# Another order of the work of three engines in the attention rounds of a fused two-block transformer kernel

### What does this kernel compute?

```python
def hybrid_layer(x, mem, ...):
    hn = rms_norm(x, g_mix)                       # 256 tokens x 1024
    q_d, k_d, v_d, q_b, k_b, v_b, q_m = split(hn @ w_in)
    q_d, k_d = rms_norm(split_heads(q_d, 6), qg_dil), rms_norm(split_heads(k_d, 6), kg_dil)
    o_dil = dilated_mixture(q_d, k_d, split_heads(v_d, 6), sl_dil)
    q_b, k_b = rms_norm(split_heads(q_b, 6), qg_moba), rms_norm(split_heads(k_b, 6), kg_moba)
    o_moba = moba_attention(q_b, k_b, split_heads(v_b, 6), sl_moba)
    k_m, v_m = split(rms_norm(mem, g_memtok) @ w_mem_kv)
    q_m, k_m = rms_norm(split_heads(q_m, 4), qg_mem), rms_norm(split_heads(k_m, 4), kg_mem)
    o_mem = memory_attention(q_m, k_m, split_heads(v_m, 4))
    y = concatenate([rms_norm(merge_heads(o_dil), og_dil), rms_norm(merge_heads(o_moba), og_moba),
                     rms_norm(merge_heads(o_mem), og_mem)]) @ w_out
    x = x + y
    return x + peer_ffn(rms_norm(x, g_ffn), w_peer_q, sub1, sub2, peer_u, peer_v)

# in each of the two later layers
    u = rms_norm_2(x, g_ffn[l]) * (1 + sc_f) + sh_f
    h = jax.nn.silu(u @ w_ffn_gate[l]) * (u @ w_ffn_up[l])
    x = x + gt_f * (h @ w_ffn_down[l])
```

### What was edited?

In the attention rounds it (1) spreads the fillers of TensorE over three places in a round instead of two and moves the square sum of the second group behind the last filler, (2) puts ScalarE's copy of a turned head ahead of the exponentials, puts the keeping of the memory values into round 6, and the root of the second group behind the rounds, (3) lets VectorE normalise a pair's second head at the start of the next round, put a low part between the two maxima, and norm the last two pairs of queries and keys before the rounds, and (4) moves the modulation rows to later rounds. In the feed-forward part ScalarE writes the high parts of the normed input one step earlier, behind the SiLU.

```diff
--- before.py
+++ after.py
@@ -154,11 +154,12 @@
 M_OUT1, L_MIX = 8, 32
 PAIRS1 = HEADS1 // 2
 GROUP_PAIRS = ((0, 1, 2), (3, 4, 5), (6, 7))
-VALUE_HALVES = {0: (4, 5, 6), 1: (7, 8, 9), 2: (10, 11, 12), 3: (13, 14, 15)}
-FILL = {1: ((("dil", 4), ("dil", 5), ("dil", 6)), (("dil", 7),)),
-        2: ((("moba", 0), ("moba", 1)), (("moba", 2),)), 3: ((("moba", 3), ("moba", 4)), (("moba", 5),)),
-        4: ((("moba", 6), ("moba", 7)), ()), 5: ((("mem", 0), ("mem", 1)), (("mem", 2), ("mem", 3))),
-        6: ((("mem", 4), ("mem", 5)), (("mem", 6), ("mem", 7)))}
+VALUE_HALVES = {0: ((4,), (5, 6)), 1: ((7,), (8, 9)), 2: ((10,), (11, 12)), 3: ((13,), (14, 15))}
+FILL = {0: ((("dil", 0), ("dil", 1), ("dil", 2), ("dil", 3)), (), ()),
+        1: ((("dil", 4),), (("dil", 5),), (("dil", 6), ("dil", 7))),
+        2: ((), (("moba", 0), ("moba", 1)), (("moba", 2),)), 3: ((), (("moba", 3), ("moba", 4)), (("moba", 5),)),
+        4: ((), (("moba", 6),), (("moba", 7),)), 5: ((), (("mem", 0), ("mem", 1)), (("mem", 2), ("mem", 3))),
+        6: ((), (("mem", 4), ("mem", 5)), (("mem", 6), ("mem", 7)))}
 FILL_MIX = {7: (0, 1), 8: (2, 3)}
 
 
@@ -910,29 +911,26 @@
                     pair_scores(p)
                 if p == 0:
                     pair_sum(7)
-                    for c in range(4):
-                        project_values("dil", c)
-                    continue
                 if p >= 2:
                     if p - 2 in (0, 3, 6):
                         pe.wait_ge(tile_out, {0: T_V, 3: T_VM, 6: T_MEM_V}[p - 2] + 2)
                     pair_values_early(p - 2)
-                if p > PAIRS1:
-                    continue
+                fills = FILL.get(p, ((), (), ()))
                 if p == 7:
                     pe.wait_ge(tile_out, T_PQ)
-                if p == PAIRS1:
+                if p == 8:
                     pe.wait_ge(score_read, 16)
-                for n in range(2):
-                    turn(2 * p - 2 + n)
-                    if (p, n) == (PAIRS1, 0):
-                        group_sum(bank[5][:, S:2 * S], GROUP_PAIRS[1])
-                    for kind, c in FILL.get(p, ((), ()))[n]:
+                for n in range(3):
+                    for kind, c in fills[n]:
                         project_values(kind, c)
-                    if p in FILL_MIX:
-                        mix_part(FILL_MIX[p][n], GROUP_PAIRS[0], True, False)
+                    if n and p in FILL_MIX:
+                        mix_part(FILL_MIX[p][n - 1], GROUP_PAIRS[0], True, False)
+                    if n < 2 and 1 <= p <= PAIRS1:
+                        turn(2 * p - 2 + n)
                 if p == 5:
                     group_sum(bank[5][:, 0:S], GROUP_PAIRS[0])
+                if p == PAIRS1:
+                    group_sum(bank[5][:, S:2 * S], GROUP_PAIRS[1])
 
             def mixed_sum(c):
                 pe.wait_ge(p_sq, c + 1)
@@ -1528,6 +1526,7 @@
                     act.wait_ge(cond_loaded, 16)
                     act.activation(cond[:, :], cond[:, :], ACT.Silu).then_inc(cond_ready, 1)
                     act.preload_act_table_set("natural_log_exp_and_others")
+            pair_root(7)
 
             def exps(a):
                 act.wait_ge(max_ready, a + 1)
@@ -1557,38 +1556,32 @@
                     evict(t + tt, v[:, tt, :], width=width)
 
             for p in range(PAIRS1 + 1):
-                parts = VALUE_HALVES.get(p, ())
+                first, second = VALUE_HALVES.get(p, ((), ()))
                 if p == 2:
                     keep_values(T_V, v_dil, 384)
-                if p == 7:
-                    keep_values(T_MEM_V, v_mem, 256)
+                if p >= 1:
+                    copy(2 * p - 2)
                 if p < PAIRS1:
                     exps(2 * p)
-                if p >= 1:
-                    copy(2 * p - 2)
-                    for h in parts[0:1]:
-                        value_high(h)
-                if p < PAIRS1:
-                    exps(2 * p + 1)
-                if p == 0:
-                    value_high(4)
-                    pair_root(7)
-                for h in parts[1:2]:
+                for h in first:
                     value_high(h)
-                if p == PAIRS1:
-                    act.wait_ge(og_sum, 2)
-                    inverse_root_of(rstd[:, S:2 * S], root[:, S:2 * S], bank[5][:, S:2 * S], 1.0 / 384).then_inc(og_root, 1)
                 if p >= 1:
                     copy(2 * p - 1)
                 if p == 4:
                     keep_values(T_VM, v_moba, 384)
-                for h in parts[2:3]:
+                if p == 6:
+                    keep_values(T_MEM_V, v_mem, 256)
+                if p < PAIRS1:
+                    exps(2 * p + 1)
+                for h in second:
                     value_high(h)
                 if p >= 2:
                     square_pair(p - 2)
                 if p == 5:
                     act.wait_ge(og_sum, 1)
                     inverse_root_of(rstd[:, 0:S], root[:, 0:S], bank[5][:, 0:S], 1.0 / 384).then_inc(og_root, 1)
+            act.wait_ge(og_sum, 2)
+            inverse_root_of(rstd[:, S:2 * S], root[:, S:2 * S], bank[5][:, S:2 * S], 1.0 / 384).then_inc(og_root, 1)
             square_pair(7)
             act.wait_ge(og_sum, 3)
             inverse_root_of(wgt2[:, 1, :], wgt2[:, 0, :], bank[4][:, 0:S], 1.0 / 256).then_inc(og_root, 1)
@@ -2033,12 +2026,11 @@
                 ffn_high(4)
                 silu(1, l * FT)
                 for f in range(2, UNSCALED):
-                    ffn_high(3 * f - 1)
-                    for c in NORMED_IN.get(f - 1, ()):
+                    for n in range(3 * f - 1, 3 * f + 2):
+                        ffn_high(n)
+                    silu(f, l * FT)
+                    for c in NORMED_IN.get(f, ()):
                         normed_high(c)
-                    ffn_high(3 * f)
-                    ffn_high(3 * f + 1)
-                    silu(f, l * FT)
                 ffn_high(3 * UNSCALED - 1)
                 with act.Fori(UNSCALED // 2 - 1, (FT - 2) // 2) as it:
                     for r in (2, 3):
@@ -2230,6 +2222,8 @@
                     norm_pair((t - 5) // 2)
                 if t < 15:
                     pair_biases((t - 3) // 2)
+            norm_pair(6)
+            norm_pair(7)
 
             def modulation_early(n):
                 if n < 8:
@@ -2286,35 +2280,33 @@
                     normed(oT[:, c, :], oT[:, c, :], vec[:, V_OG + c:V_OG + c + 1], r, og_chunk)
 
             for p in range(PAIRS1 + 2):
-                parts = VALUE_HALVES.get(p, ())
+                first, second = VALUE_HALVES.get(p, ((), ()))
+                if 1 <= p <= PAIRS1:
+                    normalise(2 * p - 1)
                 if p < PAIRS1:
                     top(2 * p)
+                for h in first:
+                    value_low(h)
+                if p < PAIRS1:
                     top(2 * p + 1)
-                if p == 0:
-                    norm_pair(6)
                 if p >= 2:
                     take(p - 2)
                 if p < PAIRS1:
                     normalise(2 * p)
-                    for h in parts[0:1] if p else ():
-                        value_low(h)
-                    normalise(2 * p + 1)
-                if p == 0:
-                    value_low(4)
-                    norm_pair(7)
-                for h in parts[1:3]:
+                for h in second:
                     value_low(h)
+                if 4 <= p < 8:
+                    modulation_early(p - 4)
                 if p == 6:
                     take_group(0)
-                if p == PAIRS1:
-                    take_group(1)
-                if 2 <= p <= 7:
-                    modulation_early(p - 2)
-                if p == PAIRS1:
-                    modulation_early(6)
-                    modulation_early(7)
-
+                if p == 8:
+                    modulation_early(4)
+                    modulation_early(5)
+
+            take_group(1)
             take_group(2)
+            for n in range(6, 8):
+                modulation_early(n)
             v.wait_ge(pos_loaded, 16)
             ang, kf, t1 = tab[:, 2, :], tab[:, 3, :], tab[:, 4, :]
             v.tensor_copy(t1, pos_i[:, :])
```

### Where does the old version spend its time?

One profiled execution on the slowest core, in us unless ns is written; L12 is line 12 of the kernel. 1 busy time (PEld: TensorE's weight loads), 2 busy tenths in 40 slices (PEclk: granted clock), 3 DMA queues, 4 the chain that ended last, 5 costly groups with the idle time before them and its releaser, 6 DMA issues.

```text
span 1918.9 us, 38686 instructions
## 1 busy us (share of the span) xinstructions
PE 1896.6 (99%) x12752; PEld 1728.4 (90%) x12752; DVE 1500.9 (78%) x3609; ACT 1157.4 (60%) x2442; POOL 233.6 (12%) x262
## 2 busy tenths in 40 slices
PE   9999999999999999999999999999999999999998
PEld 8879999999888899999989899999889989999886
DVE  6876898888778888888888488878887558888776
ACT  5645666998444444444566576665557567765555
POOL 1000795664000000000000000010000000010000
PEclk9999999999999999999999999999999999999999
DMA  8547455444775688777757633565665553355552
GB/s 311 183 166 253 157 175 166 140 142 148 262 244 195 203 306 291 281 279 289 266 203 268 198 126 119 174 209 204 248 246 176 187 179 122 132 177 186 188 192 102
DMA packets 109463, 388.33 MB, mean 202 GB/s; under 512 B 12160, under 2 KB 16528, under 8 KB 108304
## 3 DMA queue, kind: packets, MB, share of 16 engines
q1 hardware_dynamic: 95040, 335.40, 51.0%
q10 hardware_dynamic: 8096, 28.70, 4.3%
q0 software_dynamic: 6192, 22.55, 3.2%
HBM read 379.76 MB, written 6.82 MB: 201 GB/s over the span
## 4 chain that ended last, share of the span: by engine, by line
PE 88%; DVE 7%; ACT 1%; issue 1%; DVEq 1%; DMA 0%; ACTq 0%
PE bank L762 13%; PE bank L770 13%; PE bank L767 13%; PE bank L1004 8%; PE bank L1007 8%; PE bank L1010 8%; PE bank L1407 5%; PE bank L1071 3%; PE bank L1404 2%; PE bank L900 1%; PE bank L1216 1%; PE bank L1265 1%; DVE arena L2396 1%; DVE arena L2389 1%; PE bank L1165 1%
## 5 line engine op out<-in xcount | busy, mean ns | idle before, releaser
L1475 ACT ACTIVATE part_hi<-ring 128x512 fp32r<-128x512 f32 x1124 | 694.2, 626 | 365.9 <-PE bank L767 157.0
L2167 DVE TENSOR_TENSOR part_lo<-ring,part_hi 128x512 fp32r<-128x512 f32 (+1 forms) x764 | 507.6, 685 | 143.7 <-ACT part_hi L1475 135.6
L762 PE MATMUL bank<-u_hi,part_hi 128*128 128x256 f32 (+1 forms) x1888 | 545.9, 289 | 5.0 <-POOL part_lo L2069 3.4
L770 PE MATMUL bank<-u_hi,part_lo 128*128 128x256 f32 (+1 forms) x1888 | 530.2, 281 | 0.0
L767 PE MATMUL bank<-u_lo,part_hi 128*128 128x256 f32 x1808 | 506.6, 280 | 0.0
L762 PEld LDWEIGHTS bank<-u_hi,part_hi 128*128 128x128 f32 (+1 forms) x1888 | 355.1, 188 | 13.6 <-POOL part_lo L2069 4.6
L770 PEld LDWEIGHTS bank<-u_hi,part_lo 128*128 128x128 f32 (+1 forms) x1888 | 357.3, 189 | 0.0
L767 PEld LDWEIGHTS bank<-u_lo,part_hi 128*128 128x128 f32 x1808 | 340.0, 188 | 3.0
L1004 PE MATMUL bank<-part_hi,w_hi 128*128 128x512 f32 x688 | 269.3, 391 | 0.2 <-DVE w_lo L2496 0.2
L1007 PE MATMUL bank<-part_hi,w_lo 128*128 128x512 f32 x688 | 268.2, 390 | 0.0
L1010 PE MATMUL bank<-part_lo,w_hi 128*128 128x512 f32 x688 | 268.1, 390 | 0.0
(11 more groups left out here) (354 smaller groups left out, 3247.0 us busy)
## 6 DMA issues: line engine op xcount, KB each, us to landing
ring<-stream_dram SPq DMA_DIRECT2D x606, 512.0 KB, 3.4
arena<-ada_dram ACTq DMA_DIRECT2D x54, 512.0 KB, 5.0
arena<-ada_dram POOLq DMA_DIRECT2D x42, 512.0 KB, 4.5
acts_kept<-act SPq DMA_DIRECT2D x32, 128.0 KB, 3.5
arena<-acts_kept SPq DMA_DIRECT2D x4, 1024.0 KB, 6.1
xT<-x_dram SPq DMA_DIRECT2D x4, 256.0 KB, 5.7
arena<-mem_dram SPq DMA_DIRECT2D x1, 1024.0 KB, 9.4
arena<-keys_dram SPq DMA_DIRECT2D x1, 1024.0 KB, 8.4
```

The source lines that it names most:

```text
L762: m = pe.matmul(o, hi, u(cc), start=first, stop=False)
L770: m = pe.matmul(o, lo, u(cc), start=False, stop=last)
L1475: act.activation(part_hi[:, h % 4, 0:width], ring[:, n % RING, (h % 2) * width:(h % 2 + 1) * width], ACT.Copy).then_inc(hi_ready, 1)
L2167: v.tensor_tensor(part_lo[:, h % 4, 0:width], ring[:, n % RING, (h % 2) * width:(h % 2 + 1) * width], part_hi[:, h % 4, 0:width], ALU.subt ...
```

### What were the times without the change?

| what | value |
| --- | --- |
| median of 3 runs | 1919.93 us (1919.4 to 1920.62) |
| the profiled execution | 1920.62 us, span 1918.9 us |
| PE busy | 1896.6 us, 99% |
| DVE busy | 1500.9 us, 78% |
| ACT busy | 1157.4 us, 60% |
| POOL busy | 233.6 us, 12% |
| granted TensorE clock, mean | 0.999 |

### Did it help?

Run time went up by 0.62%.

The changed kernel took 1931.78 us (1930.73 to 1932.47, four runs) beside 1919.68 us for the kernel before, measured with it: a ratio of 1.0062, with a 95% interval of 1.0049 to 1.0076. It is slower by 12.1 us, where 3.7 us had been forecast.

A forecast was written before the change was run, and what follows sets the result against it. TensorE was taken to set the time in the first block's attention stage; minus 2.6, plus 1.7, 1.2, 1.5, 0.7 and 1.2 gave plus 3.7 us: 1923.6 us, range 1919.5 to 1927.5.

The forecast's parts named there:

- The feed-forward part: FFN stages: ScalarE work moves by two splits where TensorE hardly waits; put at zero.
- the late start of the second scores: Start of the attention rounds: the second scores, which ran at 72.07, wait for a new chain; 1.7 us lost.
- the last value chunk of round 1: Attention round 1: its last value chunk waits for maximum, exponentials, high and low part; about 1.2 us lost.
- the kept values: Attention: the kept dilated values queue behind two exponentials and two splits; about 1.5 us lost.
- round 3: Attention round 3: may lose 0.7 us more; from round 4 on the copy-first order hides everything.
- the wait ahead of the mix: End of attention: the second group's root and VectorE's take stand directly before the mix; about 1.2 us of new idle.
- the old waits of 2.6 us: TensorE's attention waits, to go: 1.7 us on turned-probability copies, 0.5 on kept values, 0.4 on a low part.
- the first 1.7 us: Attention start: last pair norm precedes the first maximum, then exponentials, high and low part; second scores lose 1.7 us.
- The end of the attention: The second group's square sum moves behind the last filler, its root and take before the mix; about 1.2 us lost.

### Why was the prediction wrong?

**The feed-forward part was put down as free, and that was the step that failed.** The prediction said that the change moves ScalarE's work by two weight splits at a place where TensorE hardly waits, and gave it zero. That swap, alone in the kernel before, cost 6.4 us (1926.35 beside 1919.93 us), and the rest of the change without it 5.8 us (1925.74). So the largest cause of the measured 12.1 us is the order of two independent pieces in ScalarE's list: the high parts of the normed input now come before the split of the weights that VectorE needs next. The second largest, 3.6 us, lies in the attention: one low part between two maxima in VectorE's list (below). The reading "TensorE hardly waits there" told only that the chain of the three engines met its time before. It did not tell by how much, and the prediction had not looked at who consumes the moved piece and who consumes what it overtakes. The normed input is needed by TensorE only behind the eighth step; the half slot that it now precedes is needed by VectorE at once.

**The feed-forward loss has two parts.** The piece was moved ahead of its own producer, so in four of five steps ScalarE waited 0.28 to 0.68 us for VectorE's normed input; it then wrote for 0.5 to 0.9 us, and VectorE stood idle for 1.10 us waiting for the half slot. With VectorE making the input earlier, so that ScalarE did not wait, 2.2 of the 6.4 us were left (1922.15 us). With one half slot of 0.61 us put between the SiLU and the writing, the steps had their old length of 8.50 us again and no loss was measured (1920.23 us, ratio 1.0002 with 0.9992 to 1.0012).

The Trainium skill, Perfetto Trace Analysis, section "Tensor Engine Instruction (MATMUL, LD_WEIGHTS)", states that ScalarE and VectorE work through their instructions as strict FIFOs. The trace agrees: ScalarE idled 0.67 us on the normed input, and the next three half slots ran back to back in 1.66 us as soon as it had been written.

**The attention part was read well in its places, less so in its sum.** The prediction forecast plus 3.7 us there; it was plus 5.8. Term by term, by TensorE's waits: the late start of the second scores was put at 1.7 us and was 1.75; the last value chunk of round 1 at 1.2 and was 1.24; the kept values at 1.5 and were 1.23; round 3 at 0.7 and was 1.38; the wait ahead of the mix at 1.2 and was 1.01. Of the old waits of 2.6 us, 0.26 us on the kept values stayed, and the one on a low part, 0.37 us in round 3, grew to those 1.38. Not forecast was a wait of 1.34 us for a weight slot on its way from HBM, in the middle of the mix. Round 3, put 0.7 us too low, and the slot, put at nothing, make up 2.0 of the 2.1 us; the other differences nearly cancel.

**Its account of what each cause is worth was wrong in one point.** It told the first 1.7 us as the price of one chain that begins with the early norms of the last pairs and ends with the low part ahead of the second maximum. That chain ran as told (second scores at 73.62 us, forecast near 73.7), but its two causes are not worth the same. With the norms put back behind the first maxima the first wait did go, but waits of 0.17 and 0.65 us came in its place. The norms now stood ahead of the next round's maximum, and the kernel was 5.6 us slower than the kernel before where it had been 5.8, which is within the noise; TensorE was 0.4 us ahead in the trace. The order that mattered was the low part between the two maxima: with that one piece put behind the second maximum the kernel took 1922.0 us and was 2.2 us slower than the kernel before, 3.6 us less than the attention part as changed. The low part needs a high part, which stands behind an exponential, which needs the first maximum; so VectorE waited 1.47 us on ScalarE before it read the second scores, and TensorE could not write new ones. With both put back the time was the same, 1922.2 us.

**The end of the attention** cost what was forecast: with the second group's sum, root and take put back into the last round, the wait of 1.01 us was gone and the kernel took 1924.4 us, 4.7 us more than the kernel before in place of 5.8. The intervals of the two times overlap; the wait that is gone carries the reading.

**What stays open.** The transfer waited for by the mix came with two modulation transfers that the change moved to 133.5 and 134.8 us, beside the ring's refills; before, the nearest pair was issued at 123.3 and 124.6 us. That they delayed it was not shown: with the same order of modulations the wait was absent with VectorE's low part moved (1922.0 us) and there, 1.19 us, with the norms moved back as well (1922.2 us). Each trace is one execution, so it may come and go. With the low part moved, the waits left, 1.24, 0.96, 1.01, 0.26 and 0.24 us, exceed the old 2.6 us by 1.1 us, and its profiled execution, the fastest of its kernel, was behind the kernel before by as much at the end of the mix; the rest of the 2.2 us by the medians is not placed. Whether the waits of 1.24 and 0.96 us hang on ScalarE's order or on VectorE's late normalising was not tried. The two pieces named above and the end of the attention make 11.1 of the 12.1 us.

### What carries over to other kernels?

Before moving a piece in one engine's list, find its producer and its consumer, and those of the piece that it overtakes: a piece with slack ahead of one that another engine needs at once can cost both its own length and its wait, even on an engine that is 60% busy. An engine that reads two results one after the other should not be sent to a third engine in between; here one low part between two maxima, in the first four rounds, cost 3.6 us. And when waits stand in a row, undo the causes one by one on the chip: the size of a wait in the trace is not what its removal gives (taking away one of 1.75 us gave 0.2 us by the medians and 0.4 us by the trace).

### What did the runs show of the hardware?

Matmuls start closer together than they last, so short waits do not show as idle time. In the feed-forward stage the products of 258 columns last 0.28 us and start 0.12 us apart. In the run with the swap and with VectorE making the normed input first, no wait on a low part is listed in these stages at all, yet two starts lie 0.39 us apart (1300.07 and 1300.46 us) and the kernel took 2.2 us more. In the changed kernel TensorE's idle time, span less busy, grew from 22.3 to 31.3 us, 9.0 us of the 11.8 us that the span grew; the busy time of the same 12752 matmuls grew by the other 2.8 us.

The Trainium skill, Perfetto Trace Analysis, section "Identifying the Most-Contended Engine", says that the share of time in which matmuls are busy is not a good measure of how close a kernel is to roofline, because pipelined instructions look smaller in the trace. The trace agrees that it says little: the share went only from 99% to 98%, and 2.8 of the 11.8 us lost are counted as busy. The period of a repeated step, here from one SiLU to the next (8.51 and 9.27 us), measured the loss where the idle time could not.
